# A merge stage and an output projection with its norm, made one stage

## What was changed

Both stages stand in one block. Per merge chunk, VectorE makes both gate products, both sums, then the weights' remainder, then both remainders of `merged` (each now signalled through `m_low`). TensorE waits in the first `w_o` chunk tensor by tensor for `m_low`. The partition sums of `x` are taken one chunk behind the projection, and the squares are summed over partitions by eight matmuls rather than by seven VectorE additions and one matmul. `mean` and `rstd` live in a buffer of the merge, and the squares in the gates' tensors.

```diff
-def output_and_merge(nc, m, w, yf, yr, yf_parts, yr_parts, cols, spare, t, sgbuf, merged):
+def merge_to_norm(nc, m, w, yf, yr, yf_parts, yr_parts, cols, spare, t, sgbuf, merged):
...
-    F, FOX = 4, 4
+    F, FOX, MEAN, SPREAD = 4, 4, 0, 1
+    mean, rstd = t[:, 0, :], t[:, 1, :]
...
-            m.stream.loads(sp, "merge")
...
@@ -2249,6 +2252,26 @@
                 fox(k)
...
             for k in range(4):
                 rwkv(k)
+
+            def sum_x(k):
+                pe.wait_ge(x_made, k + 1)
+                return nc.tensor.matmul(m.ps[:, MEAN, :], m.ones[:], m.xT[:, k, :], start=k == 0, stop=k == KT - 1)
+
+            for n in range(KT):
+                v = [x.rearrange("p (c f) -> p c f", c=KT) for x in m.stream.weights(pe, "w_o", n)]
+                for c in range(KT):
+                    if n == 0:
+                        pe.wait_ge(m_low, c + 1)
+                    last = times(nc, m.ps[:, n, :], [x[:, c, :] for x in v], [x[:, c, :] for x in merged],
+                                 start=c == 0, stop=c == KT - 1)
+                last.then_inc(m.chunk_done, 1)
+                if n >= 1:
+                    sum_x(n - 1)
+            sum_x(KT - 1).then_inc(x_summed, 1)
+            for k in range(KT):
+                pe.wait_ge(x_squared, k + 1)
+                last = nc.tensor.matmul(m.ps[:, SPREAD, :], m.ones[:], sg[k], start=k == 0, stop=k == KT - 1)
+            last.then_inc(x_summed, 1)
...
                     nc.scalar.copy(merged[0][:, n, :], sg[KT + n]).then_inc(m_high, 1)
+            for n in range(KT):
+                m.stream.done(act, "w_o", n)
+                m.stream.high(act, "w_o", n)
+            for k in range(KT):
+                act.wait_ge(x_centred, k + 1)
+                nc.scalar.activation(sg[k], m.xT[:, k, :], ACT.Square).then_inc(x_squared, 1)
+            act.wait_ge(x_eased, 1)
+            inverse_root(nc, act, rstd, x_rooted, 0)
+            for k in range(KT):
+                act.wait_ge(x_scaled, k + 1)
+                nc.scalar.activation(m.xT[:, k, :], m.xT[:, k, :], ACT.Identity, bias=m.v("ln1_b")[:, k:k + 1])
...
             for k in range(4):
                 m.stream.done(dve, "merge", 4 + k)
-                m.stream.low(dve, "merge", 4 + k)
-                for n in (2 * k, 2 * k + 1):
+                both = (2 * k, 2 * k + 1)
+                for n in both:
                     dve.wait_ge(sg_loaded[2 + n // 4], 16 if n < 4 else 32)
                     nc.vector.tensor_tensor(sg[KT + n], sg[KT + n], m.ps[:, n, :], ALU.mult).then_inc(paired, 1)
+                for n in both:
                     dve.wait_ge(paired, n + 1)
                     dve.wait_ge(gated, n + 1)
                     nc.vector.tensor_tensor(sg[KT + n], sg[KT + n], sg[n], ALU.add).then_inc(added, 1)
+                m.stream.low(dve, "merge", 4 + k)
+                for n in both:
                     dve.wait_ge(m_high, n + 1)
-                    nc.vector.tensor_tensor(merged[1][:, n, :], sg[KT + n], merged[0][:, n, :].bitcast(F32), ALU.subtract)
-
...
-def output_and_norm(nc, m, high, low):
-
...
+                    nc.vector.tensor_tensor(merged[1][:, n, :], sg[KT + n], merged[0][:, n, :].bitcast(F32), ALU.subtract
+                                            ).then_inc(m_low, 1)
             for n in range(KT):
                 m.stream.done(dve, "w_o", n)
                 nc.vector.scalar_tensor_tensor(out=m.xT[:, n, :], in0=m.xT[:, n, :], scalar=ALPHA, in1=m.ps[:, n, :],
-                                               op0=ALU.mult, op1=ALU.add).then_inc(bank_free, 1)
+                                               op0=ALU.mult, op1=ALU.add).then_inc(x_made, 1)
                 m.stream.low(dve, "w_o", n)
-            link = Chain(dve, chain_s)
...
-            link(nc.vector.tensor_scalar(mean[:], m.ps[:, 0, :], 1.0 / D, None, ALU.mult))
+            dve.wait_ge(x_summed, 1)
+            nc.vector.tensor_scalar(mean, m.ps[:, MEAN, :], 1.0 / D, None, ALU.mult).then_inc(mean_made, 1)
+            dve.wait_ge(mean_made, 1)
             for k in range(KT):
-                link(nc.vector.tensor_tensor(m.xT[:, k, :], m.xT[:, k, :], mean[:], ALU.subtract))
-            for k in range(1, KT):
-                dve.wait_ge(squared, k + 1)
-                if k >= 2:
-                    dve.wait_ge(added, k - 1)
-                nc.vector.tensor_tensor(sq[:, 0, :], sq[:, 0, :], sq[:, k, :], ALU.add).then_inc(added, 1)
-            dve.wait_ge(summed, 2)
-            link(nc.vector.tensor_scalar(rstd[:], m.ps[:, 1, :], 1.0 / D, LN_EPS, ALU.mult, ALU.add))
-            dve.wait_ge(rooted, 2)
+                nc.vector.tensor_tensor(m.xT[:, k, :], m.xT[:, k, :], mean, ALU.subtract).then_inc(x_centred, 1)
+            dve.wait_ge(x_summed, 2)
+            nc.vector.tensor_scalar(rstd, m.ps[:, SPREAD, :], 1.0 / D, LN_EPS, ALU.mult, ALU.add).then_inc(x_eased, 1)
+            dve.wait_ge(x_rooted, 2)
             for k in range(KT):
                 nc.vector.scalar_tensor_tensor(out=m.xT[:, k, :], in0=m.xT[:, k, :], scalar=m.v("ln1_g")[:, k:k + 1],
-                                               in1=rstd[:], op0=ALU.mult, op1=ALU.mult).then_inc(scaled, 1)
+                                               in1=rstd, op0=ALU.mult, op1=ALU.mult).then_inc(x_scaled, 1)
```

More of the change, by code:

```diff
@@ L2189, in _ @@
                     read_tu(it, l)
-def output_and_merge(nc, m, w, yf, yr, yf_parts, yr_parts, cols, spare, t, sgbuf, merged):
+def merge_to_norm(nc, m, w, yf, yr, yf_parts, yr_parts, cols, spare, t, sgbuf, merged):
     names = ("summed", "centred", "squared", "spread", "eased", "logged", "rooted", "scaled", "shifted", "timed", "yf_high",
-             "yf_low", "yr_high", "yr_low", "gated", "paired", "added", "m_high")
+             "yf_low", "yr_high", "yr_low", "gated", "paired", "added", "m_high", "m_low", "x_made", "x_summed", "mean_made",
+             "x_centred", "x_squared", "x_eased", "x_rooted", "x_scaled")
     (summed, centred, squared, spread, eased, logged, rooted, scaled, shifted, timed, yf_high, yf_low, yr_high, yr_low,
-     gated, paired, added, m_high) = (m.sem("om_" + n) for n in names)
+     gated, paired, added, m_high, m_low, x_made, x_summed, mean_made, x_centred, x_squared, x_eased, x_rooted,
+     x_scaled) = (m.sem("om_" + n) for n in names)
     sg_loaded = [m.sem(f"om_sg_loaded{n}") for n in range(4)]
-    F, FOX = 4, 4
+    F, FOX, MEAN, SPREAD = 4, 4, 0, 1
+    mean, rstd = t[:, 0, :], t[:, 1, :]
     sg = [cols[:, n, 1:T + 1] if n < 14 else spare[:, n - 14, :] for n in range(2 * KT)]
@@ L2211, in _ @@
                 sp.dma_start(spare[:, 0:2, :], sgbuf[14:16].rearrange("n p t -> p n t")).then_inc(sg_loaded[n], 16)
-            m.stream.loads(sp, "merge")
+            m.stream.loads(sp, "merge", "w_o")
         @block.tensor
@@ L2381, in _ @@
                 nc.vector.scalar_tensor_tensor(out=m.xT[:, n, :], in0=m.xT[:, n, :], scalar=ALPHA, in1=m.ps[:, n, :],
-                                               op0=ALU.mult, op1=ALU.add).then_inc(bank_free, 1)
+                                               op0=ALU.mult, op1=ALU.add).then_inc(x_made, 1)
                 m.stream.low(dve, "w_o", n)
-            link = Chain(dve, chain_s)
-            dve.wait_ge(summed, 1)
-            link(nc.vector.tensor_scalar(mean[:], m.ps[:, 0, :], 1.0 / D, None, ALU.mult))
+            dve.wait_ge(x_summed, 1)
+            nc.vector.tensor_scalar(mean, m.ps[:, MEAN, :], 1.0 / D, None, ALU.mult).then_inc(mean_made, 1)
+            dve.wait_ge(mean_made, 1)
             for k in range(KT):
-                link(nc.vector.tensor_tensor(m.xT[:, k, :], m.xT[:, k, :], mean[:], ALU.subtract))
-            for k in range(1, KT):
-                dve.wait_ge(squared, k + 1)
-                if k >= 2:
-                    dve.wait_ge(added, k - 1)
-                nc.vector.tensor_tensor(sq[:, 0, :], sq[:, 0, :], sq[:, k, :], ALU.add).then_inc(added, 1)
-            dve.wait_ge(summed, 2)
-            link(nc.vector.tensor_scalar(rstd[:], m.ps[:, 1, :], 1.0 / D, LN_EPS, ALU.mult, ALU.add))
-            dve.wait_ge(rooted, 2)
+                nc.vector.tensor_tensor(m.xT[:, k, :], m.xT[:, k, :], mean, ALU.subtract).then_inc(x_centred, 1)
+            dve.wait_ge(x_summed, 2)
+            nc.vector.tensor_scalar(rstd, m.ps[:, SPREAD, :], 1.0 / D, LN_EPS, ALU.mult, ALU.add).then_inc(x_eased, 1)
+            dve.wait_ge(x_rooted, 2)
             for k in range(KT):
                 nc.vector.scalar_tensor_tensor(out=m.xT[:, k, :], in0=m.xT[:, k, :], scalar=m.v("ln1_g")[:, k:k + 1],
-                                               in1=rstd[:], op0=ALU.mult, op1=ALU.mult).then_inc(scaled, 1)
+                                               in1=rstd, op0=ALU.mult, op1=ALU.mult).then_inc(x_scaled, 1)
 def peer_scores(nc, m, high, low, x4, scores, xs):
@@ L3213, in build_program @@
                     with ExitStack() as parts:
```

(5 more changed lines are left out.)

## What the kernel has to compute

```python
# second block, one layer
...
y = ((y - mu) * lax.rsqrt(var + GN_EPS)).reshape(B, S, RWKV_WIDTH) * ln_g + ln_b     # end of y_rwkv
y = (y + bonus.reshape(B, S, RWKV_WIDTH)) * g
...
merged = (jax.nn.sigmoid(gate_fox) * (y_fox @ p_fox[l])
          + jax.nn.sigmoid(gate_rwkv) * (y_rwkv @ p_rwkv[l]))
x = _layer_norm(DN_ALPHA * x + merged @ w_o[l], ln1_g[l], ln1_b[l])
...
def _layer_norm(x, g, b):
    xf = x.astype(jnp.float32)
    mu = jnp.mean(xf, axis=-1, keepdims=True)
    var = jnp.mean(jnp.square(xf - mu), axis=-1, keepdims=True)
    return ((xf - mu) * lax.rsqrt(var + LN_EPS) * g + b).astype(x.dtype)
```

## Where the time went without the edit

| what | value |
|---|---|
| time, median of 3 runs | 3166.83 us (3164.41 to 3168.72) |
| time of the profiled execution | 3169.04 us, span 3167.0 us |
| mean granted TensorE clock | 0.941 |
| TensorE busy over the span | 2811.5 us (89%) |
| VectorE busy | 2068.2 us (65%) |
| ScalarE busy | 1243.3 us (39%) |
| `w_low` subtraction (helper line L169), mean of one | 1225 ns |

### One profiled run, no edit

How to read it: one execution, slowest core, us unless ns; L and a number is a source line. 1 busy time by engine, 2 the same in 40 slices (tenths; PEclk the granted TensorE clock), 3 DMA queues, 4 the chain that set the end, 5 groups by cost and what they waited for, 6 DMA issues and landing times. The chain is left out here.

```text
span 3167.0 us, 38933 instructions
## 1 busy us (share of the span) xinstructions
PE 2811.5 (89%) x14455; PEld 2298.3 (73%) x14455; DVE 2068.2 (65%) x3627; ACT 1243.3 (39%) x1707; POOL 412.3 (13%) x374
## 2 busy tenths in 40 slices
PE   7988979998975999778997799998998979999997
PEld 2875547777754866467866589998998967777776
DVE  2238337777764235755545427898888749998987
ACT  2248436777653236410022333333333323333332
POOL 0000010000010000100000000111110125555541
PEclk9999979999997989889888899999999989999999
DMA  7351358999971322200012226767886899999996
GB/s 269 92 176 46 114 225 319 363 363 365 363 274 57 94 63 61 77 20 1 1 67 71 89 81 168 233 208 235 254 244 176 247 338 390 397 398 394 398 385 232
DMA packets 374572, 660.88 MB, mean 209 GB/s; under 512 B 121200, under 2 KB 269936, under 8 KB 353520
## 3 DMA queue, kind: packets, MB, share of 16 engines
q1 hardware_dynamic: 194480, 417.71, 38.6%
q0 software_dynamic: 45792, 166.74, 14.0%
q10 hardware_dynamic: 134112, 73.94, 7.8%
HBM read 571.28 MB, written 87.03 MB: 208 GB/s over the span
## 5 line engine op out<-in xcount | busy, mean ns | idle before, releaser
L169 DVE TENSOR_TENSOR w_low<-raw,w_high 128x1024 fp32r<-128x1024 f32 x362 | 443.3, 1225 | 510.8 <-ACT w_high L160 507.6
L160 ACT CAST w_high<-raw 128x1024 fp32r<-128x1024 f32 x362 | 379.2, 1048 | 484.0 <-PE ps L324 474.0
L322 PE MATMUL ps<-x_high,w_high 128*128 128x384 f32 (+1 forms) x1456 | 523.7, 360 | 18.0 <-DVE x_low L2477 11.4
L324 PE MATMUL ps<-x_high,w_low 128*128 128x384 f32 (+1 forms) x1456 | 515.3, 354 | 0.0
L323 PE MATMUL ps<-x_low,w_high 128*128 128x384 f32 (+1 forms) x1456 | 515.2, 354 | 0.0
L266 DVE TENSOR_TENSOR wide_low<-wide_raw,wide_high 128x2048 fp32r<-128x2048 f32 x138 | 314.2, 2290 | 105.8 <-ACT wide_high L259 105.0
L2525 POOL DMA_INDIRECT sp_rows<-in_u_rows,sp_flat x128 | 182.7, 1427 | 1319.0 <-DVE sp_flat L2823 685.5
L322 PE MATMUL ps<-w_high,po_both_high 128*128 128x512 f32 x768 | 306.8, 400 | 36.0 <-DVE po_both_low L3008 35.2
L322 PEld LDWEIGHTS ps<-x_high,w_high 128*128 128x128 f32 x1456 | 275.2, 189 | 53.1 <-issue 35.6
L323 PE MATMUL ps<-w_low,po_both_high 128*128 128x512 f32 x768 | 304.1, 396 | 0.0
L324 PE MATMUL ps<-w_high,po_both_low 128*128 128x512 f32 x768 | 304.0, 396 | 0.0
(11 more groups left out here) (518 smaller groups left out, 4908.1 us busy)
## 6 DMA issues: line engine op xcount, KB each, us to landing
wide_raw<-in_w_experts SPq DMA_DIRECT2D x138, 1024.0 KB, 7.8
raw<-in_u SPq DMA_DIRECT2D x128, 512.0 KB
raw<-in_v SPq DMA_DIRECT2D x128, 512.0 KB
ada_raw<-in_ada_w SPq DMA_DIRECT2D x24, 1024.0 KB, 5.3
hbuf<-ph_h SPq DMA_DIRECT2D x128, 192.0 KB
gbuf<-ph_staged ACTq DMA_DIRECT2D x6, 4096.0 KB, 36.3
xT<-hbuf ACTq DMA_DIRECT2D x124, 192.0 KB
xT<-gbuf ACTq DMA_DIRECT2D x124, 192.0 KB
```

What stands on the lines that cost most here:

```text
L160: self.m.nc.scalar.copy(self.m.w_high[:, n % AHEAD, :], self.m.raw[:, n % RAW, :]).then_inc(self.m.high_done, 1)
L169: self.m.nc.vector.tensor_tensor(self.m.w_low[:, n % AHEAD, :], self.m.raw[:, n % RAW, :], self.m.w_high[:, n % AHEAD, :].bitcast(F32), AL ...
L322: nc.tensor.matmul(out, w[0], a[0], start=start, stop=False, **more)
L324: return nc.tensor.matmul(out, w[1], a[0], start=False, stop=stop, **more)
```

## Timing with the edit

New time over old: 0.9928, so faster.

The changed kernel takes 3145.29 us (median of 4 runs, 3138.59 to 3148.27); the kernel before took 3167.62 us beside it (4 runs). The ratio is 0.9928, 95% interval 0.991 to 0.9946, so 22 us less, between 17 and 29. The profiled span fell from 3167.0 to 3146.5 us, 20.5 us.

A forecast was written before the change was run, and what follows sets the result against it. TensorE was the engine to fill, held up by VectorE where the change acts. 15.2 us less at the first projection chunk, 0.5 allowed for the sums of x and 3.5 less in the norm made 18.2: 3148.6 us (3144.0 to 3154.5).

The forecast's parts named there:

- VectorE's backlog at the end of the merge: Merge to projection: with VectorE reordered to 5.0 us a pair, the first projection chunk ends 15.2 us earlier.
- 13.0 for the gap: TensorE between its last merge matmul and first projection matmul: the 13 us of idle time goes.
- 2.6 for the cold restart: First projection chunk: 2.6 us less, since TensorE no longer restarts cold (8.06 us against 5.45 for the next).
- 0.6 back for waits: First projection chunk: TensorE's waits for tensors 6 and 7 of `merged` take back 0.6 us.
- The sums of x: Between projection chunks: moving the sixteen passes (7.03 us) gains nothing, last one waits for its tensor; 0.5 us allowed for changing matrices.
- The norm: Squares' sums: seven additions go, 5.0 us less; TensorE perhaps slow after a 2.2 us gap, costing 1.5; 3.5 counted.
- The total: After the norm: what follows is as before, 18.2 us earlier.
- The rival: Projection: interleaved sums or matrix changes put TensorE at half clock, 47 us more at worst, less 18: 3195 us; chance slower 0.02.

## Review

### Why the prediction was right

Forecast were 3148.6 us (3144.0 to 3154.5); measured 3145.29.

The stretch that is spoken of runs from ScalarE's first rounding of the merge's input `yf` to its first rounding of the normed `x`: 149.88 us before the change, 130.67 us after it.

**Main cause: VectorE's backlog at the end of the merge.** Before the change VectorE made product, sum and remainder of one tensor after the other, waiting about 0.7 us for ScalarE in each, 6.97 us for a pair against 5.44 for a chunk of TensorE. TensorE was done with the merge 13.00 us before it could begin the projection, and began it cold. The prediction put the end of the first projection chunk 15.2 us earlier, though its three terms, 13.0 for the gap, 2.6 for the cold restart and 0.6 back for waits, add up to 15.0; it came 15.05 us earlier in the stretch (80.94 to 65.89 us). The 0.6 was near too: with 0.24 us idle in it, the chunk took 5.98 us from its first matmul to the next chunk's first, 0.54 above 5.44. With VectorE's old order and the wait for all eight tensors put back in the one block, the new norm left in, the gap was 12.54 us again, the first chunk 14.82 us later than in the changed kernel and the kernel 3167.59 us, no faster than before (ratio 0.9993, 0.998 to 1.0006). The trace of before named TensorE's own sequencer at the block's start as releaser of the 13.00 us; that row could be read as the price of the border between two blocks, and without the border the gap was 0.46 us shorter and the first chunk done 0.23 us sooner.

**The two halves of it.** The prediction took them in one sum. Alone, the new order is worth 7.24 us (the first chunk still cold, that is at TensorE's lower clock, after 5.01 us idle) and the early start 4.85 (TensorE starves for 6.1 us and runs the second chunk at a granted clock of 0.74). Together they give 14.82, since the 0.24 us that TensorE now waits leave the clock at 1.00. The 2.6 us that the prediction counted for the restart are real: before the change the first chunk after the gap took 8.06 us and the next 5.45.

**The sums of x.** The prediction said that moving them gains nothing and allowed 0.5 us of loss; they cost 0.77. With the sums put back behind the projection the kernel's stretch was 0.79 us shorter (129.88 against 130.67 us) and the part from first chunk to mean 44.94 instead of 45.72 us. The term was a little low, and changing matrices is the least of it: a sum between chunks costs 0.90 us (6.34 against 5.44 us a chunk), one in a row 0.88 (7.03 / 8), which is about 0.13 us for the six that lie ahead of the last chunk's end. The rest arises behind that end, estimated from the trace's rows: the last two sums take 2.07 instead of 1.76 us (twice 0.88), as TensorE waits for the last tensor of x while VectorE adds the residual, and the mean starts about 0.35 us behind them instead of 0.03, as VectorE first takes the remainder of a weight chunk. The prediction named the first of these waits without a price and not the second.

**The norm.** The prediction counted 5.0 us less for the squares' sums and took 1.5 off for a clock that might fall in the gap ahead of them, 3.5 in all; in the profiled execution the part from the start of the mean to the summed squares took 9.31 instead of 14.17 us, 4.86 less. This is the step that was mis-sized most, by 1.36 us: the clock stayed up there. The squares' matmuls took 7.14 us at a granted clock of 1.00 behind 2.48 us idle. But the slow case exists, and at nearly the price given: in two of the kernels run for comparison the same matmuls behind the same 2.48 us took 8.83 and 8.84 us, 1.7 more where the prediction had allowed 1.5. With the additions back on VectorE the part was 3.87 us longer, so they, and the cold matmul behind them, carried at least that much of the 4.86; between the kernel before and that one only 0.99 us is left, which is what the centring without its link waits can have brought there. In an execution in which the clock falls the part takes 11.00 us, and the gain is 3.17. That the clock stayed up in the profiled one is luck; the 3.5 lies between the two.

**The total.** 19.2 us in the stretch against 18.2 forecast. The measured 22 (17 to 29) hold the 19.2 within their interval. Whether the change brought any of the rest isn't shown: the stretch's own start wanders by 9.5 us between executions whose code ahead of it is the same.

**The rival.** The prediction had the kernel slower by 28 us if the sums between the chunks held TensorE at the low clock over the projection. The granted clock was 1.00 over 43 us of it, TensorE busy all the while, and the chunks with a sum took 6.34 us each, so none of it happened.

### What to carry to other kernels

Where one engine feeds another in a chain of short steps through a third, do the like steps of a pair together: the wait for the partner then falls behind work that is there anyway, and an engine that lagged can run ahead. Let the consumer wait per tensor rather than for the last one, and do both, since half a cure may still leave a gap that costs the clock. Moving work of a saturated engine from behind a loop into it gains nothing by itself; look at what its end waits for then, and at what the engine that takes the result is still busy with. And read a gap whose releaser is the sequencer at a block's start by what ended last in the block before.

### What the runs showed of the hardware

After the same 2.48 us of idle TensorE, the same sixteen passes took 7.14 us twice and 8.83 or 8.84 us twice (and 7.14 us after 2.17 us idle in the kernel with the sums of x behind the projection). The view by stretches of the changed kernel, then of the kernel with both parts of the merge undone:

```profile
1744.60:1751.80 7.20, 7.14 (x16) 2.94 (x16) 3.53 (x6) 5.48 (x8) 0.00 (x0) 1.00 0.18 55
```

```profile
1763.00:1765.20 2.20, 0.00 (x0) 0.00 (x0) 2.17 (x5) 0.60 (x2) 0.00 (x0) 1.00 0.21 57
1765.20:1774.10 8.90, 8.82 (x16) 3.50 (x16) 3.58 (x6) 5.52 (x9) 0.00 (x0) 0.81 0.15 45
```

The clock was still granted in full during the gap and fell only in the work after it, to a mean of 0.81, although TensorE had been given the same work and the same idle time. In the slow case it was 0.79 in the first microsecond of the sums, 0.50 in the three behind it, and 1.00 after that. The Trainium skill, "TensorE: Matmul & The Clock Gate", section "What's actually happening", says that the array is throttled by default, that activity releases it, and that activity is looked at on a clock of its own, which doesn't start anew with the program, so that the same kernel can show different numbers of cold matmuls. The four traces agree with that: 7.14 and 8.84 us behind equal gaps. That clock itself shows in no run here.

By contrast the longer gaps, 5.01, 12.54 and 13.00 us, were each followed by a cold chunk (8.64, 8.30 and 8.06 us against 5.45), and 0.24 us was not (granted clock 1.00). In the kernel with VectorE's old order alone TensorE restarted at 1.00 behind 1.74 us idle (0.39 to 0.50 us a matmul) and at 0.50 behind 3.29 us (0.63 to 0.80 us). In the time of a whole kernel a difference of 1.7 us is lost in the wandering of the rest.
